# Indexer key LayerNorm tiles and the q/qi/k projection chunks issued in alternation

**Profiler page.** The page is one execution under the profiler, slowest core; times in us unless marked ns, Lnnn a source line. Parts: engine busy times, 40 slices in busy tenths (PEclk is TensorE's granted clock), DMA queues, the critical chain, the costliest instruction groups (busy, mean ns, idle before and its releaser), DMA issues.

```text
span 2005.1 us, 20770 instructions; the slowest of 8 cores (1945.4 to 2005.1 us)
## 1 busy us (share of the span) xinstructions
PE 1491.3 (74%) x6008; PEld 559.1 (28%) x6008; DVE 822.9 (41%) x1409; ACT 603.8 (30%) x1148; POOL 213.1 (11%) x555
## 2 busy tenths in 40 slices
PE   2269356278648896669888999794655998989997
PEld 1134111022102221121222344341222443434443
DVE  1422446654774447741233442122661242322324
ACT  2111223333453333743333112121552212021221
POOL 0000210300030000210000012222331001000000
PEclk9999656565655655565789899897877999999999
DMA  7212000000000000060000500209939819275441
GB/s 174 107 21 17 1 1 1 1 1 1 1 0 1 1 0 0 1 142 5 0 1 0 84 1 1 43 22 176 233 126 178 127 50 174 53 145 95 108 71 42
DMA packets 69006, 110.50 MB, mean 55 GB/s; under 512 B 9632, under 2 KB 51744, under 8 KB 68640
## 3 DMA queue, kind: packets, MB, share of 16 engines
q0 software_dynamic: 55216, 56.51, 19.7%
q1 hardware_dynamic: 13680, 52.66, 7.8%
HBM read 144.70 MB, written 20.97 MB: 83 GB/s over the span
## 4 chain that ended last, share of the span: by engine, by line
PE 59%; DVE 19%; DMA 9%; issue 7%; POOL 3%; ACT 2%; DVEq 1%; POOLq 0%; SPq 0%; ACTq 0%
PE psum L1130 11%; PE psum L1104 9%; PE psum L610 6%; PE psum L933 5%; DVE arena L811 5%; PE psum L856 5%; DVE arena L699 4%; DMA arena<-w_up 4%; PE psum L793 4%; PE psum L790 4%; PE psum L442 4%; PE psum L618 3%; PE psum L780 3%; DMA arena<-x 3%; PE psum L944 3%
## 5 line engine op out<-in xcount | busy, mean ns | idle before, releaser
L1104 PE MATMUL psum<-arena 128*128 128x512 bf16 x1024 | 230.6, 389 | 39.8 <-DMA arena<-w_up 39.8
L796 ACT ACTIVATE arena<-psum 128x512 bf16<-128x512 f32 (+1 forms) x320 | 165.8, 533 | 280.7 <-PE psum L793 279.5
L780 PE MATMUL psum<-arena 128*128 128x512 bf16 (+1 forms) x320 | 147.9, 480 | 104.8 <-DVE arena L814 77.0
L1130 PE MATMUL psum<-arena 128*128 128x512 bf16 x1024 | 221.7, 379 | 0.0
L790 PE MATMUL psum<-arena 64*128 64x512 bf16 (+1 forms) x320 | 151.2, 472 | 45.6 <-DVE arena L814 39.6
L793 PE MATMUL psum<-arena 128*128 128x512 bf16 (+1 forms) x320 | 152.7, 477 | 0.3 <-ACT arena L761 0.3
L610 PE MATMUL psum<-arena 128*128 128x512 bf16 (+3 forms) x304 | 128.6, 516 | 28.7 <-DVE arena L814 17.0
L1104 PEld LDWEIGHTS psum<-arena 128*128 128x128 bf16 x1024 | 101.9, 100 | 167.7 <-issue 52.6
L811 DVE RECIPROCAL arena<-psum 64x512 f32<-64x512 f32 x32 | 107.3, 3354 | 98.8 <-PE psum L780 98.3
L699 DVE TENSOR_SCALAR_CACHE_REDUCE arena<-arena 128x896 bf16<-128x896 f32 (+3 forms) x70 | 112.1, 1602 | 66.7 <-POOL arena L718 62.5
L1109 DVE TENSOR_TENSOR arena<-arena 128x512 bf16<-128x512 bf16 x128 | 53.9, 425 | 198.7 <-ACT arena L1107 198.3
(11 more groups left out here) (108 smaller groups left out, 1463.8 us busy)
## 6 DMA issues: line engine op xcount, KB each, us to landing
arena<-w_up POOLq DMA_DIRECT2D x32, 1024.0 KB, 10.0
arena<-x SPq DMA_DIRECT2D x32, 512.0 KB, 4.5
arena<-w_in POOLq DMA_DIRECT2D x9, 1024.0 KB, 16.8
arena<-w_down POOLq DMA_DIRECT2D x8, 1024.0 KB, 54.6
h_scr<-arena SPq DMA_DIRECT2D x16, 512.0 KB, 4.4
arena<-h_scr SPq DMA_DIRECT2D x16, 512.0 KB, 13.2
out<-arena SPq DMA_DIRECT2D x16, 512.0 KB, 2.6
xT_scr<-arena SPq DMA_DIRECT2D x1, 4096.0 KB, 13.0
```

The costliest lines, as they stand in the source:

```text
L780: T.op("pe", lambda e: e.matmul(out=ao_, lhsT=va_, rhs=pv_, start=(j_ == 0), stop=(j_ == jmax)), reads=[va_, pv_], writes=[ao_], inc=(j_ = ...
L796: T.op("act", lambda e: e.activation(out=pv, in_=p, func=AF.Exp, scale=0.125), reads=[p], writes=[pv])
L1104: T.op("pe", lambda e: e.matmul(out=p, lhsT=l, rhs=r, start=(c == 0), stop=(c == NCH - 1)), reads=[l, r], writes=[p], inc=(c == NCH - 1))
L1130: T.op("pe", lambda e: e.matmul(out=p, lhsT=l, rhs=rr, start=(f == 0), stop=(f == NF - 1)), reads=[l, rr], writes=[p], inc=(f == NF - 1))
```

**Old kernel.**

| | before |
|---|---|
| time, median of 2 runs | 1995.46 us (1988.77 to 2002.15) |
| profiled execution, its time | 2006.13 us |
| profiled execution, span of the slowest core | 2005.1 us |
| spans of the 8 cores | 1945.4 to 2005.1 us |
| TensorE busy | 1491.3 us (74%) |
| VectorE busy | 822.9 us (41%) |
| ScalarE busy | 603.8 us (30%) |
| GpSimd busy | 213.1 us (11%) |

**Task.**

```python
z = x @ w_in[l]
(b_gate, c_gate, u, q, k, v, qi, ki, wi, gates) = jnp.split(z, offs, axis=-1)
...
ki = layer_norm(ki, idx_k_norm_g[l], idx_k_norm_b[l])
y_b = dsa_sparse_attention(
    q.reshape(b, s, N_HEADS, HEAD_DIM),
    k.reshape(b, s, N_KV_HEADS, HEAD_DIM),
    v.reshape(b, s, N_KV_HEADS, HEAD_DIM),
    qi.reshape(b, s, IDX_HEADS, IDX_DIM), ki, wi)
```

**Modification.** The key tiles become one generator of 32 steps (projection and normalisation; transpose and copy), the 40 projection chunks another of 40 steps. A scheduler takes one step of each in turn, key step first, until both are exhausted. The weights of q, k and v are loaded before this loop instead of behind parts of it. The eviction of wi goes from ScalarE to VectorE, between two operations of the normalisation, and the small buffers of the normalisation have three copies instead of two.

```diff
@@ -452,69 +452,86 @@
         else:
             T.op("dve", lambda e: e.tensor_copy(out=dst, in_=src), reads=[src], writes=[dst])
 
-    kiT2 = AR.alloc("kiT2", [S], BF16)
-    wi = AR.alloc("wi", [NT, 8], F32)
-    for tt in range(NT):
-        b = PS.get()
-        p = PS.f32(b)[:, 0:72]
-        for c in range(NCH):
-            l = xT[:, c, tt * 128:(tt + 1) * 128]
-            r = w_kw[:, c, :]
-            T.op("pe", lambda e: e.matmul(out=p, lhsT=l, rhs=r, start=(c == 0), stop=(c == NCH - 1)),
-                 reads=[l, r], writes=[p], inc=(c == NCH - 1))
-        st = AR.ralloc("kst", [8], F32, 2)
-        mv = AR.ralloc("kmv", [4], F32, 2)
-        kn = AR.ralloc("kn", [64], F32, 2)
-        kn2 = AR.ralloc("kn2", [128], BF16, 2)
-        pk = p[:, 0:64]
-        T.op("dve", lambda e: e.bn_stats(out=st[:, 0:6], in_=pk), reads=[pk], writes=[st])
-        T.op("dve", lambda e: e.bn_aggr(out=mv[:, 0:2], in_=st[:, 0:6]), reads=[st], writes=[mv[:, 0:2]])
-        rstd_from_var(mv)
-        T.op("dve", lambda e: e.tensor_scalar(out=kn, in0=pk, scalar1=mv[:, 0:1], scalar2=mv[:, 2:3],
-                                              op0=ALU.subtract, op1=ALU.mult), reads=[pk, mv], writes=[kn])
-        T.op("dve", lambda e: e.tensor_tensor(out=kn, in0=kn, in1=ikg, op=ALU.mult), reads=[kn, ikg], writes=[kn])
-        T.op("dve", lambda e: e.tensor_tensor(out=kn2[:, 0:64], in0=kn, in1=ikb, op=ALU.add),
-             reads=[kn, ikb], writes=[kn2[:, 0:64]])
-        T.op("dve", lambda e: e.tensor_copy(out=kn2[:, 64:128], in_=kn2[:, 0:64]), reads=[kn2[:, 0:64]],
-             writes=[kn2[:, 64:128]])
-        wsrc = p[:, 64:72]
-        wdst = wi[:, tt, :]
-        T.op("act", lambda e: e.copy(out=wdst, in_=wsrc), reads=[wsrc], writes=[wdst])
-        b2 = PS.get()
-        pb = PS.bf16(b2)[:, 0:128]
-        T.op("pe", lambda e: e.transpose(out=pb, in_=kn2, identity=ident), reads=[kn2, ident], writes=[pb])
-        kd = kiT2[:, tt * 128:(tt + 1) * 128]
-        T.op("act", lambda e: e.copy(out=kd, in_=pb), reads=[pb], writes=[kd])
-        for n_ in ("kst", "kmv", "kn", "kn2"):
-            AR.release(n_)
-    AR.release("w_kw")
-    for n_ in ("kst", "kmv", "kn", "kn2"):
-        AR.rfree(n_)
-    stop("B1")
-
-    qiT = AR.alloc("qiT", [4, S], BF16)
     w_q = load_w_cols("w_q", C_Q, 512)
-    for j in range(4):
-        proj_feat(w_qi, j * 128, None,
-                  lambda m, p, j=j: evac_copy(qiT[:, j, m * 512:(m + 1) * 512], p))
-    AR.release("w_qi")
-    stop("B2")
     w_k = [AR.alloc("w_k%d" % g, [NCH, 128], BF16) for g in range(2)]
     for g in range(2):
         for half in range(2):
             dstw = w_k[g][:, :, half * 64:(half + 1) * 64]
             T.dma("pool", dstw, w_in_v[:, :, C_K + g * 64:C_K + (g + 1) * 64], "w_k%d%d" % (g, half), writes=[dstw])
     w_v = load_w_cols("w_v", C_V, 128)
+    kiT2 = AR.alloc("kiT2", [S], BF16)
+    wi = AR.alloc("wi", [NT, 8], F32)
+    qiT = AR.alloc("qiT", [4, S], BF16)
     qT = AR.alloc("qT", [4, S], BF16)
-    for j in range(4):
-        proj_feat(w_q, j * 128, None,
-                  lambda m, p, j=j: evac_copy(qT[:, j, m * 512:(m + 1) * 512], p))
-    AR.release("w_q")
     kT2 = AR.alloc("kT2", [2, S], BF16)
-    for g in range(2):
-        proj_feat(w_k[g], 0, None,
-                  lambda m, p, g=g: evac_copy(kT2[:, g, m * 512:(m + 1) * 512], p))
-    AR.release("w_k0"); AR.release("w_k1")
+
+    def ki_gen():
+        for tt in range(NT):
+            b = PS.get()
+            p = PS.f32(b)[:, 0:72]
+            for c in range(NCH):
+                l = xT[:, c, tt * 128:(tt + 1) * 128]
+                r = w_kw[:, c, :]
+                T.op("pe", lambda e: e.matmul(out=p, lhsT=l, rhs=r, start=(c == 0), stop=(c == NCH - 1)),
+                     reads=[l, r], writes=[p], inc=(c == NCH - 1))
+            st = AR.ralloc("kst", [8], F32, 3)
+            mv = AR.ralloc("kmv", [4], F32, 3)
+            kn = AR.ralloc("kn", [64], F32, 3)
+            kn2 = AR.ralloc("kn2", [128], BF16, 3)
+            pk = p[:, 0:64]
+            T.op("dve", lambda e: e.bn_stats(out=st[:, 0:6], in_=pk), reads=[pk], writes=[st])
+            T.op("dve", lambda e: e.bn_aggr(out=mv[:, 0:2], in_=st[:, 0:6]), reads=[st], writes=[mv[:, 0:2]])
+            rstd_from_var(mv)
+            T.op("dve", lambda e: e.tensor_scalar(out=kn, in0=pk, scalar1=mv[:, 0:1], scalar2=mv[:, 2:3],
+                                                  op0=ALU.subtract, op1=ALU.mult), reads=[pk, mv], writes=[kn])
+            wsrc = p[:, 64:72]
+            wdst = wi[:, tt, :]
+            T.op("dve", lambda e: e.tensor_copy(out=wdst, in_=wsrc), reads=[wsrc], writes=[wdst])
+            T.op("dve", lambda e: e.tensor_tensor(out=kn, in0=kn, in1=ikg, op=ALU.mult), reads=[kn, ikg], writes=[kn])
+            T.op("dve", lambda e: e.tensor_tensor(out=kn2[:, 0:64], in0=kn, in1=ikb, op=ALU.add),
+                 reads=[kn, ikb], writes=[kn2[:, 0:64]])
+            T.op("dve", lambda e: e.tensor_copy(out=kn2[:, 64:128], in_=kn2[:, 0:64]), reads=[kn2[:, 0:64]],
+                 writes=[kn2[:, 64:128]])
+            yield
+            b2 = PS.get()
+            pb = PS.bf16(b2)[:, 0:128]
+            T.op("pe", lambda e: e.transpose(out=pb, in_=kn2, identity=ident), reads=[kn2, ident], writes=[pb])
+            kd = kiT2[:, tt * 128:(tt + 1) * 128]
+            T.op("act", lambda e: e.copy(out=kd, in_=pb), reads=[pb], writes=[kd])
+            yield
+
+    def projB_gen():
+        for (w, wc0, dst) in ([(w_qi, j * 128, qiT[:, j, :]) for j in range(4)]
+                              + [(w_q, j * 128, qT[:, j, :]) for j in range(4)]
+                              + [(w_k[g], 0, kT2[:, g, :]) for g in range(2)]):
+            for m in range(4):
+                b = PS.get()
+                p = PS.f32(b)
+                for c in range(NCH):
+                    l = w[:, c, wc0:wc0 + 128]
+                    r = xT[:, c, m * 512:(m + 1) * 512]
+                    T.op("pe", lambda e: e.matmul(out=p, lhsT=l, rhs=r, start=(c == 0), stop=(c == NCH - 1)),
+                         reads=[l, r], writes=[p], inc=(c == NCH - 1))
+                evac_copy(dst[:, m * 512:(m + 1) * 512], p)
+                yield
+
+    def run2(ga, gb, ra, rb):
+        alive = [True, True]
+        gens = [ga, gb]
+        while any(alive):
+            for q, reps in ((0, ra), (1, rb)):
+                if not alive[q]:
+                    continue
+                for _ in range(reps):
+                    try:
+                        next(gens[q])
+                    except StopIteration:
+                        alive[q] = False
+                        break
+    run2(ki_gen(), projB_gen(), 1, 1)
+    AR.release("w_kw"); AR.release("w_qi"); AR.release("w_q"); AR.release("w_k0"); AR.release("w_k1")
+    for n_ in ("kst", "kmv", "kn", "kn2"):
+        AR.rfree(n_)
     stop("B3")
     Vaug = [[AR.alloc("Vaug%d%d" % (g, e), [NT, 128], BF16) for e in range(2)] for g in range(2)]
     for g in range(2):
```

**Predicted.** One tile's chain bounds the key stage (61.8 us), TensorE the projection (70 plus 1.7), together 133; interleaved 114 at full clock, 141 at low, about 120 expected: 13 us gained, 1982 us, range 1966 to 2000.

**Effect.** New time over old: 0.9813, so faster.

The changed kernel takes 1962.73 us (median of 11 runs) against 2001.23 us (10 runs) before: a ratio of 0.9813 with a 95% interval of 0.9771 to 0.9854, a gain of 37 us (29 to 46). Ratios, and the means over cores further down, use undisturbed runs alone (the profiled execution before was not one: cores 4 to 7 were 1.3% longer there in the median), so a median of all runs can stand a little off them.

What follows compares the result with a forecast made beforehand.

Steps and rivals of the forecast that it cites:

- Its mechanism: Key stage: one projection chunk goes into each tile's TensorE wait; a 1.75 us chunk hides about half of 3.6.
- The clock: Interleaved key tiles: the remaining gap puts TensorE's clock in doubt; a mixture nearer full, about 120 us; 141 if low.
- its sum for the two stages at the full clock: Key and projection stages: 16 tiles take 100 us, the 8 chunks left over 14, together 114.
- The comparison with the attention stage: Sign for clock doubt: in attention TensorE was busy 90.17 of 100 us at a granted clock of only 0.62.
- The other sign: Sign for clock doubt, projection stage: the first chunk made ScalarE wait 3.25 us, twice the later ones.
- The tile: Interleaved key tile at full clock: 0.64 + 3.6 + 0.27 + 1.75 = 6.3 us.
- The wi copy: Key tile's VectorE chain: one short copy added, 0.18 us, about 0.3 with its gap.
- The push of the chain by VectorE's evictions: Key tile: VectorE's evictions may push the normalisation chain by 0.2 us.
- The stages behind only start earlier: Stages after key tiles and projection: they only start earlier, so the 13 us gained lie on the path setting the end.

**Why the prediction failed on the size.**

The main cause of the measured 37 us is the one that was forecast: the alternation puts a projection chunk into the wait of TensorE in each key tile. TensorE's waits for the normalisation fell from 50.5 to 26.3 us, the key matmuls of a tile from 0.64 to 0.42 us, and the two stages (key tiles and projection chunks) from 134.0 to 105.5 us. With all key tiles put ahead of all chunks again and the rest of the change kept, the kernel took 2006.43 us, 1.002 times the time before (0.9983 to 1.0056). With the alternation kept and its stage started 32 us later by idle time, the ratio was 1.0007. So the gain is the alternation's, and it acts by letting all later stages start earlier.

The forecast was a gain of 13 us and a time of 1982 us. Its mechanism was right; two terms of its sum for the two stages were mis-sized, and a third part of the gain, behind these stages, it did not have.

1. **The clock.** The prediction took the gap of nearly 2 us that stays in each tile as a reason for TensorE to drop to its low level part of the time, and so raised its sum for the two stages at the full clock, 114 us, to about 120. On four cores, the slowest among them, the granted clock was 1.00 in windows of the whole alternating stage, with 13.46 us busy of 20 in the first of them; on the other four it fell once, and their two stages took 1.2 us more at most. The worry was sound in kind and misplaced in size: when the chain was lengthened by seven more short copies, gaps of 3.4 to 3.7 us went with a granted clock between 0.69 and 0.91 on the slowest core, and the stages took 152 us in the mean over cores. The comparison with the attention stage (busy 90% at a clock of 0.62) misled: here TensorE was busy for a smaller share at 1.00. The other sign, a wait of ScalarE of 3.25 us for the first chunk, "twice the later ones", was misread, since ScalarE evicts every second chunk and waited 2.87 us for its next one; the first chunk did take twice as long, as its matmuls follow one another every 0.43 us and later ones every 0.22. The Trainium skill, "TensorE: Matmul & The Clock Gate", section "What's actually happening", says that the throttled level is the default and that activity releases it. The trace agrees at the start of the alternation: the first chunk took 3.41 us, one 20 us later 1.72. The same page of the Trainium skill, section "HAM oscillation — how this bites in real kernels", tells of waits after which the clock falls for every burst; the run with the longer chain shows such falls in part of its tiles, the changed kernel none on four cores and one on each of the others.

2. **The tile.** Even at the full clock the prediction had 6.3 us for a tile, against 5.63 measured, 10 us over 16 tiles. It took 0.64 us for the key matmuls and 0.27 for the transpose from the kernel before, where both ran at the low level, and added the durations end to end. In the changed kernel the key matmuls take 0.42, because they run behind chunks at the full level: in the run with the longer chain they took 0.42 us at a granted clock of 1.00 and 0.68 at 0.50. And the next chunk starts 0.05 us after the start of the transpose, whose end overlaps it. The wi copy, put at 0.3, costs nothing: it fits into the 0.45 us between two VectorE operations of which the second needs the first. The push of the chain by VectorE's evictions was put at 0.2 and is about 0.34: the statistics start 0.45 us after the key matmuls instead of 0.11.

   The two steps together are the local miss: 28.5 us gained where 13 were forecast.

3. **"The stages behind only start earlier."** The time fell by some 9 us more than the stage did, with an interval from 0.7 to 17 us. In the mean over cores the forecast's step holds, against the kernel before in the same rounds. Where the later stages were brought forward by 26 us without alternation (normalisation of 12 key tiles left out, ratio 0.9866, 0.9789 to 0.9943), the mean span fell by 26.6 us. Where idle time ahead of the alternating stage left the later stages a start 10.9 us earlier or 3.2 us later than before, it fell by 10.5 and rose by 2.9. For the changed kernel it is 1939.4 us, 33 us below the mean of all rounds before, with a start 29 us earlier; as the kernel before differs by 6 us from one group of rounds to another, the 4 or 5 us over are not shown to be a gain. What is left lies in the slowest core, which sets the metric: it was 19.5 us above the mean of its run after the change, and 26 to 29 us before (21.9 and 26.9 with the two idle times, 25.5 with the shortened keys). No run shows why. The top-k and attention stages run on one core at a granted clock of 0.83 and on another at 0.57 over the same 120 us. The time from the v projection to the first conv matmul went from 733 to 776 us over the cores of the profile before and from 744 to 753 after, but two profiles of the kernel with the order alone put back gave 746 to 752 and 738 to 779, so a narrow range does not belong to the alternation alone. What decides the clock that a core gets in those stages stays open.

**What to carry to other kernels.**

A serial chain on other engines that stalls TensorE is worth what independent matmuls can fill: count the wait, not the busy shares, and subtract the length of one filler from it. Gaps of 1.7 us in tiles of 5.6 left the clock at its full level here, but for one fall on half of the cores; gaps of 3.4 to 3.7 us in tiles of 7.6 to 8.4 did not. So hiding half of a wait paid for that half. Add up starts, not durations, along TensorE's order, and take each duration from rows at the clock level at which the step will run. Compare means over cores of the same rounds where the slowest core scatters.

**What the hardware showed that was not expected.**

- A VectorE copy of 0.16 us between two operations of 64 columns, the second of which needs the first, left them 0.45 us apart, as without it.
- One program on 8 cores with equal work settles at different clocks. In the profile before it is 0.83 and 0.57 over the same 120 us, with TensorE busy 98.64 and 102.63 us of them, and these two cores took 738 and 776 us from the v projection to the first conv matmul. With 13 memsets ahead of the changed stage two cores had 0.79 and 0.57, and took 740 and 770 us.
- The column of the granted clock read 1.00 for the first chunk of the kernel before, whose matmuls of 512 columns followed one another every 0.43 us, twice the 0.22 of later ones, so the spacing of matmuls has to be read beside it.
- With the alternation in place 32 us of idle time ahead of it cost the full gain of 37 us.
